# First attention layer's feed-forward: the first gate-and-up tile pair is multiplied from the residual without the norm, and the norm factor and the shift product are applied to its output

## The chip, the cores and the metric

The kernel runs on one core of a Trainium2 chip. Times are device microseconds (us) of one execution. A core has a matrix engine (TensorE, in the rows PE for the matmuls and PEld for the weight loads that overlap them), VectorE (DVE), ScalarE (ACT), GpSimd (POOL) and SyncE (SP), whose queue issues nearly all loads here. Each engine runs its own instructions in order and waits for the others by semaphores. Matmul results go to the 8 PSUM banks of 128 x 512 floats; everything else lives in SBUF.

## The reference, cut to what matters

Two blocks follow each other: a convolution-and-retention block, then two layers of attention (`l` = 0 and 1) over 256 latent tokens and, in layer 0, 256 context tokens as well. The end of layer 0 is what the change touches:

```python
h = h + g_m * y                                    # y: output projection ("wo0")
h = h + g_f * swiglu(modulate(rmsnorm_2(h, norm_ffn[i]), sh_f, sc_f), w_gate_up, w_down)
# modulate(xn, shift, scale) = xn * (1 + scale) + shift
# swiglu(x): g, u = split(x @ w_gate_up); (silu(g) * u) @ w_down
```

The context tokens go through the same with modulation rows of their own. The modulation rows (shift, scale, gate, six sets a layer) are themselves a product, silu(c) @ w + b, with 96 tiles of 128 rows in the two layers.

## The kernel before

Features lie on the partitions: `h`, `y`, `xh`, `xl` are 8 tiles (`KT`, index k) of 128 features by 512 tokens (256 latent, 256 context). A matrix product at nearly float32 precision is made of three matmuls in a reduced float format: high weights times high input, high weights times low input, low weights times high input (`three`, L1154 to L1156). High is the rounded value, low what is left.

**Weights.** They stream in units of 512 KB (128 x 1024 floats) through four slots: SP loads one into `raw` (L410), ACT rounds it into `wh` (`high`, L683), POOL writes the rest into `wl` (`low`, L573). A phase of the model is a row of steps of two units. `wo0` has 4 steps, `gu0` (gate and up of layer 0) has 22, each step giving one pair of tiles, 128 gate features and the 128 up features that belong to them. Below, units 0, 1, 2 ... are those of gu0: step s uses units 2s and 2s+1. A unit can be loaded when the unit four before it has gone through POOL, and rounded when the matmuls of the unit four before it are done (`units_done`).

**The norm between wo0 and gu0.** While wo0 runs, DVE adds each finished pair to `h` (`take_gated`, L1920), ACT squares it (`square_pair`, L740 and L745) and DVE adds the squares up. After the last pair PE sums the squares over the partitions (`column`, L1262), ACT takes the root (L722), DVE the reciprocal (L1708), PE spreads it over the partitions into PSUM bank 4 (`rstd_ps`, L1300), and `modulate` on DVE (L1739, L1747) with `split_shifted` on ACT (L784) makes `xh` and `xl` tile by tile. In three places of this chain `norm_sum` gives PE something to do, the `waiting` tuple: 6, 3 and 26 matmuls on constants whose result nobody reads (`keep_busy`, L1241). gu0's first step waits for each tile k of `xl`.

**After each step of gu0.** ACT takes silu of the gate tile (L960), DVE multiplies by the up tile (`ft`, L1939), which frees the pair's banks (`bank_free`), ACT rounds (`fh`, L964), DVE writes the rest (`fl`, L1943). Pairs use banks 0, 1 and 2, 3 by turns.

**Modulation rows woven into gu0.** Each step also makes two of the remaining modulation rows (`condition`): a 512 KB row block is loaded by SP into one of two slots (`ada_late`, L440), and DVE multiplies it with the two conditioning vectors and sums (L1788, L1791). The vectors stand in PSUM banks 4 to 7 (`csb_late`), where ACT puts them (`condition_to`, L832) once the norm is done. Row r is loaded when row r-2 has been used (`ada_used`), row 0 only when all of `xl` is ready, because its slot lies in `y`. SP takes these loads in one written order with the weights. At the start of gu0 that order is: units 0 to 5, rows 0 and 1, rows 2 and 3, rows 4 and 5, units 6 and 7, rows 6 and 7, unit 8, unit 9, row 8, and so on:

```python
for u_ in ((0, 1, 2, 3, 4, 5), ())[i] if s == 0 else ((), (6, 7))[i] if s == 2 else ():
    load(u0 + u_, (u0 + u_) % SLOTS)
turn = (((), (), (0, 1), (2, 3)), ((), (0, 1), (), (2, 3)))[i][s]
```

The rows of a step are used by DVE ahead of that step's `ft`.

## Time and profile before

| | us |
|---|---|
| median of 3 runs (lowest, highest) | 1417.59 (1414.61, 1417.66) |
| the profiled execution, its own time | 1416.38 |
| its span, first to last instruction | 1414.6 |
| PE matmuls, busy | 1379.5 (98%) |
| POOL, busy | 849.9 (60%) |
| DVE, busy | 744.1 (53%) |
| ACT, busy | 619.5 (44%) |

Times inside the kernel are counted from the span's start. PE is called busy while a matmul is anywhere in its pipeline, so a busy PE can still wait for its weights or run at the lower of its two clocks.

### The profile page before, as it was taken

How to read it: one execution, taken by the hardware profiler on the slowest of the kernel's cores; microseconds unless marked ns; L12 is line 12 of the kernel's file. 1: busy time of each engine (PE TensorE's matmuls, PEld its weight loads, DVE VectorE, ACT ScalarE, POOL GpSimd, SP SyncE). 2: the span in 40 equal slices, each digit the busy share in tenths (PEclk: the TensorE clock that was granted, in tenths of full speed). 3: DMA queues.
4: the chain of work that ended last, by engine and by line, in shares of the span. 5: the costliest groups of instructions: out<-in, count | busy, mean ns of one | idle time of the engine just before them, and what ended most of it. 6: DMA issues, size and time to landing. Idle time of an engine off the chain costs nothing.

```text
span 1414.6 us, 24879 instructions
## 1 busy us (share of the span) xinstructions
PE 1379.5 (98%) x8766; PEld 1221.5 (86%) x8766; DVE 744.1 (53%) x1354; ACT 619.5 (44%) x1001; POOL 849.9 (60%) x424
## 2 busy tenths in 40 slices
PE   9999999999999998899999999999999999999998
PEld 8999999999988877787888888888888788888897
DVE  5986557655535458537555556322614483444411
ACT  6476444445534454524322333222422365555552
POOL 6867888898376465324444444544365443688895
PEclk9999999999999998999999999999999999999999
DMA  7744778885322212114555655543483101455563
GB/s 282 255 136 165 252 274 320 293 302 161 100 90 75 90 61 60 60 60 156 200 180 192 220 179 210 191 151 131 114 228 104 35 30 60 141 186 181 189 209 104
DMA packets 83149, 227.30 MB, mean 161 GB/s; under 512 B 23824, under 2 KB 29200, under 8 KB 82832
## 3 DMA queue, kind: packets, MB, share of 16 engines
q1 hardware_dynamic: 82640, 224.91, 47.4%
q10 hardware_dynamic: 448, 1.57, 0.5%
q8 instruction: 38, 0.62, 0.2%
q14 instruction: 23, 0.19, 0.0%
HBM read 222.26 MB, written 1.05 MB: 158 GB/s over the span
## 4 chain that ended last, share of the span: by engine, by line
PE 42%; issue 32%; POOL 22%; DVE 2%; ACT 1%; DMA 1%; POOLq 0%; DVEq 0%; SPq 0%; ACTq 0%
POOL wl L573 19%; PE ps L1154 8%; PE ps L1156 8%; PE ps L1155 8%; PE ps L1160 6%; PE ps L1161 3%; PE ps L1231 1%; PE ps L1232 1%; PE ps L1233 1%; PE ps L1637 1%; PE ps L1262 1%; PE ps L1558 1%; POOL xhl L593 1%; PE ps L1579 1%; PE ps L1651 1%
## 5 line engine op out<-in xcount | busy, mean ns | idle before, releaser
L573 POOL TENSOR_TENSOR wl<-raw,wh 128x1024 fp32r<-128x1024 f32 x310 | 747.2, 2433 | 495.8 <-ACT wh L683 495.7
L1154 PE MATMUL ps<-xhl,wh 128*128 128x256 f32 (+1 forms) x1344 | 448.2, 333 | 7.1 <-POOL wl L573 2.5
L1155 PE MATMUL ps<-xhl,wh 128*128 128x256 f32 (+1 forms) x1344 | 441.8, 329 | 0.0
L1156 PE MATMUL ps<-xhl,wl 128*128 128x256 f32 (+1 forms) x1344 | 441.8, 329 | 0.0
L683 ACT ACTIVATE wh<-raw 128x1024 fp32r<-128x1024 f32 x310 | 321.3, 1054 | 269.5 <-PE ps L1156 172.6
L1154 PEld LDWEIGHTS ps<-xhl,wh 128*128 128x128 f32 x1344 | 255.6, 190 | 38.8 <-POOL wl L573 5.7
L1156 PEld LDWEIGHTS ps<-xhl,wl 128*128 128x128 f32 x1344 | 255.6, 190 | 22.9
L1155 PEld LDWEIGHTS ps<-xhl,wh 128*128 128x128 f32 x1344 | 255.9, 190 | 21.5
L1154 PE MATMUL ps<-fh,wh 128*128 128x256 f32 (+1 forms) x528 | 168.8, 320 | 0.6 <-POOL wl L573 0.6
L1156 PE MATMUL ps<-fh,wl 128*128 128x256 f32 (+1 forms) x528 | 168.6, 319 | 0.0
L1155 PE MATMUL ps<-fl,wh 128*128 128x256 f32 (+1 forms) x528 | 168.5, 319 | 0.0
L1160 PE MATMUL ps<-xhl,wh 128*128 128x512 f32 x352 | 125.1, 400 | 1.2 <-DVE xhl L1747 0.8
L1920 DVE SCALAR_TENSOR_TENSOR h<-ps,mod,h 128x256 f32<-128x256 f32 x48 | 20.3, 478 | 167.2 <-PE ps L1156 167.2
L1154 PEld LDWEIGHTS ps<-fh,wh 128*128 128x128 f32 x528 | 99.3, 188 | 9.1 <-POOL wl L573 1.0
L1155 PEld LDWEIGHTS ps<-fl,wh 128*128 128x128 f32 x528 | 99.3, 188 | 8.1
L1156 PEld LDWEIGHTS ps<-fh,wl 128*128 128x128 f32 x528 | 99.3, 188 | 8.0
L960 ACT ACTIVATE sil<-ps 128x256 f32<-128x256 f32 (+1 forms) x66 | 30.0, 454 | 157.8 <-PE ps L1156 157.8
L1161 PE MATMUL ps<-xhl,wl 128*128 128x256 f32 x352 | 98.9, 281 | 0.0
L1939 DVE TENSOR_TENSOR ft<-sil,ps 128x256 f32<-128x256 f32 (+1 forms) x66 | 33.7, 510 | 100.9 <-ACT sil L960 100.9
L1943 DVE TENSOR_TENSOR fl<-ft,fh 128x256 f32 (+2 forms) x66 | 58.7, 889 | 49.9 <-ACT fh L964 49.9
L1160 PEld LDWEIGHTS ps<-xhl,wh 128*128 128x128 f32 x352 | 66.1, 188 | 19.0 <-DVE xhl L1747 1.4
L1788 DVE SCALAR_TENSOR_TENSOR unread<-ada_late,ps 128x1024 bf16<-128x1024 f32 x56 | 68.3, 1219 | 14.2 <-DMA ada_late<-wada 8.9
(249 smaller groups left out, 1928.8 us busy)
## 6 DMA issues: line engine op xcount, KB each, us to landing
raw<-wall SPq DMA_DIRECT2D x310, 512.0 KB, 3.8
ada_late<-wada SPq DMA_DIRECT2D x56, 512.0 KB, 3.4
ada<-wada SPq DMA_DIRECT2D x40, 512.0 KB, 5.1
bias<-rpb SPq DMA_DIRECT2D x16, 256.0 KB, 6.1
h<-xin SPq DMA_DIRECT2D x4, 512.0 KB, 5.2
sww<-qk SPq DMA_DIRECT2D x16, 128.0 KB, 2.4
csb<-cond SPq DMA_DIRECT2D x1, 1024.0 KB, 5.7
sw<-u ACTq DMA_DIRECT2D x2, 512.0 KB, 6.4
```

What stands on the lines that cost most here:

```text
L573: nc.gpsimd.tensor_tensor(wl[:, slot, :, :], raw[:, slot, :, :], wh[:, slot, :, :].bitcast(F32), ALU.subtract).then_inc(lo_ready, 1)
L683: nc.scalar.activation(wh[:, slot, :, :], raw[:, slot, :, :], ACT.Copy).then_inc(hi_ready, 1)
L960: nc.scalar.activation(sil[:, j, 0:n], tile_bank(j, 0, n, split), ACT.Silu)\
L1154: nc.tensor.matmul(o, wa, xa, start=start, stop=False, skip_group_check=True)
L1155: nc.tensor.matmul(o, wa, xb, start=False, stop=False, skip_group_check=True)
L1156: return nc.tensor.matmul(o, wb, xa, start=False, stop=stop, skip_group_check=True)
L1160: nc.tensor.matmul(o, wa, xhl[:, :, k, 0:SEQ], start=k == 0, stop=False, skip_group_check=True)
L1161: return nc.tensor.matmul(o[:, SEQ:2 * SEQ], wb, xh[:, k, 0:SEQ], start=False, stop=k == KT - 1, skip_group_check=True)
L1788: V.scalar_tensor_tensor(junk, unit, 1.0, both[0], ALU.mult, ALU.mult, accum_out=mod_flat[:, at_, 0]).then_inc(S("ada_half"), 1)
L1920: ins = V.scalar_tensor_tensor(h[:, k, t], tile_bank(p % 2, o, n)[:, t], mod[:, l, row, c:c + 1], h[:, k, t], ALU.mult, ALU.add)
L1939: V.tensor_tensor(ft[:, j, 0:n], sil[:, j, 0:n], tile_bank(j, 1, n, ph.name in JOINED), ALU.mult)\
L1943: V.tensor_tensor(fl[n][:, f1, :].rearrange("p a b -> p (a b)"), ft[:, j, 0:n], fh[n][:, f1, :].rearrange("p a b -> p (a b)").bitcast(F32) ...
```

## The change

The first step of gu0 no longer reads the normed input. While wo0 runs, ACT and DVE make a second high and low pair `xu` of h * gain * (1 + scale) alone, with the two shift vectors as two more columns (258 columns for each half of the tokens). In place of the constant matmuls of `norm_sum`, PE multiplies the first step's weights with `xu`: 4 of its 16 groups before the sum of the last squares, 1 before the spreading, 11 after it; a group is one 128 x 128 weight tile times both halves of the tokens, six matmuls. The result lies in banks 0, 1 (latent) and 5, 6 (context). Once the norm factor is known, ACT keeps a copy of it in SBUF (`spread`), DVE multiplies the four output tiles by it in PSUM, and the shift's product is added as a bias, in the silu for the gate tile and in DVE's product for the up tile. As banks 5 and 6 are taken, the conditioning vectors are put into PSUM only after this first pair is done, and the rows of step 0 are used after it, right ahead of those of step 1. ACT rounds units 2 and 3 at the end of wo0 and units 4 and 5 at the start of the first pair's work. SP's order of loads is unchanged, and so is layer 1. Branches of the diff that only a second such layer would take are left out here.

```diff
+LED = ("gu0",)
...
+        def led_banks(n, c):
+            return ps[:, 5:7, :] if n == SEQ or c else ps[:, 0:2, :]
...
+                        if ahead:
+                            ahead(j // ph.per_pair - 1)
+                if ahead:
+                    for u_ in range(2 * (ph.step0 + ph.steps) + 2, 2 * (ph.step0 + ph.steps) + 4):
+                        high(u_, u_ // SLOTS + 1, u_ % SLOTS)
                 square_pair(ph, name, n, 3, src)
+                if ahead:
+                    ahead(3)
                 root(name, n)
...
+            def unscaled_high(l, n, p):
+                if p == 0:
+                    shift = mod[:, l, section(l, 3):section(l, 3) + KT, :]
+                    nc.scalar.activation(xu[n][:, 0, :, :, SEQ:SEQ + 2], shift.unsqueeze(2).to_broadcast([P, KT, n // SEQ, 2]),
+                                         ACT.Copy).then_inc(S("xu_high"), 1)
+                for k in (2 * p, 2 * p + 1):
+                    for c in range(n // SEQ):
+                        ins = nc.scalar.activation(xu[n][:, 0, k, c, 0:SEQ], h[:, k, c * SEQ:c * SEQ + SEQ], ACT.Copy,
+                                                   scale=gsc[:, l, 1, k, c:c + 1])
+                    ins.then_inc(S("xu_high"), 1)
...
+                    if between and k in between:
+                        between[k]()
...
+                def first_led():
+                    pair_done(act, ph, 0, 0)
+                    for c in range(n // SEQ):
+                        nc.scalar.activation(led[:, c, :], led_banks(n, c)[:, :, SEQ + c], ACT.Copy).then_inc(S("led_bias"), 1)
+                    u_ = 2 * (ph.step0 + 2)
+                    for u_ in range(u_ + (ph.name in JOINED), u_ + 2):
+                        high(u_, u_ // SLOTS + 1, u_ % SLOTS)
+                    preload(ACT.Silu)
+                    act.wait_ge(S("f_lo"), f0 + 1)
+                    for c in range(n // SEQ):
+                        act.wait_ge(S(f"led_{ph.name}"), c + 1)
+                        ins = nc.scalar.activation(sil[:, 0, c * SEQ:c * SEQ + SEQ], led_banks(n, c)[:, 0, 0:SEQ], ACT.Silu,
+                                                   bias=led[:, c, 0:1])
+                    ins.then_inc(S("silu_ready"), 1)
+                    act.wait_ge(bank_free, ph.pair0 + 3)
+                    nc.scalar.activation(fh[n][:, 0, :], ft[:, 0, 0:n], ACT.Copy).then_inc(S("f_hi"), 1)
+                    if ph.name == "gu0":
+                        condition_to(csb_late)
...
+                if ph.name in LED:
+                    first_led()
+                    body(0, 2, 1)
...
+                def keep_spread():
+                    nc.scalar.activation(spread[n][:], rstd_ps[:, 0:n], ACT.Copy).then_inc(S("spread_kept"), 1)
+                stream_summed(PH[f"wo{l}"], f"f{l}", n, h, (lambda p: unscaled_high(l, n, p)) if led_ahead else None)
+                if led_ahead:
+                    u_ = 2 * (PH["gu1"].step0 + 2)
+                    between = {7: keep_spread}
...
+                if l == 0 and not led_ahead:
                     for half in range(2):
                         condition_to(csb_late, (half,))
...
+            def led_groups(ph, l, n, first, last):
+                for g in range(first, last):
+                    half, o, kk = g // 8, g // 4 % 2, g % 4
+                    if g == 0:
+                        banks_ready(ph, 0, 0)
+                    if g % 8 == 0:
+                        unit_ready(ph, 0, 0, half)
+                    k, slot, cols = HALF * half + kk, (2 * ph.step0 + half) % SLOTS, slice(o * P, o * P + P)
+                    if o == 0:
+                        pe.wait_ge(S("xu_ready"), led_before(l) + k + 2)
+                    for c in range(n // SEQ):
+                        mm = three(led_banks(n, c)[:, o, 0:SEQ + 2], wh[:, slot, kk, cols], wl[:, slot, kk, cols],
+                                   xu[n][:, 0, k, c, :], xu[n][:, 1, k, c, :], k == 0, k == KT - 1)
+                    if g % 8 == 7:
+                        mm.then_inc(units_done, 1)
...
-                                    if fresh and o == 0 and pair == 0:
+                                    if fresh and o == 0 and pair == led and (not led or isinstance(i, int)):
...
+                elif led:
+                    body(0, 1)
+                    with pe.Fori(1, ph.iters) as i:
+                        body(i)
...
-                norm_sum(f"f{l}", n, waiting=(10, 3, 13) if l else (6, 3, 26))
+                if f"gu{l}" in LED:
+                    ends = (0, 5, 7, 16) if l else (0, 4, 5, 16)
+                    norm_sum(f"f{l}", n, waiting=[lambda a=a, b=b: led_groups(PH[f"gu{l}"], l, n, a, b)
+                                                  for a, b in zip(ends, ends[1:])])
...
+            def unscaled_low(l, n, p):
+                def wait():
+                    xu_count[0] += 1
+                    dve.wait_ge(S("xu_high"), xu_count[0])
+                if p == 0:
+                    wait()
+                    shift = mod[:, l, section(l, 3):section(l, 3) + KT, :]
+                    V.tensor_tensor(xu[n][:, 1, :, :, SEQ:SEQ + 2], shift.unsqueeze(2).to_broadcast([P, KT, n // SEQ, 2]),
+                                    xu[n][:, 0, :, :, SEQ:SEQ + 2].bitcast(F32), ALU.subtract).then_inc(S("xu_ready"), 1)
+                for k in (2 * p, 2 * p + 1):
+                    wait()
+                    for c in range(n // SEQ):
+                        ins = V.scalar_tensor_tensor(xu[n][:, 1, k, c, 0:SEQ], h[:, k, c * SEQ:c * SEQ + SEQ],
+                                                     gsc[:, l, 1, k, c:c + 1], xu[n][:, 0, k, c, 0:SEQ].bitcast(F32),
+                                                     ALU.mult, ALU.subtract)
+                    ins.then_inc(S("xu_ready"), 1)
...
+                        if ahead:
+                            unscaled_low(l, n, p - 1)
...
+                if ahead:
+                    unscaled_low(l, n, 3)
...
+                def first_led():
+                    dve.wait_ge(S("f_lo"), f0 + 1)
+                    dve.wait_ge(S("spread_kept"), 2 if n == SEQ and "gu0" in LED else 1)
+                    for c in range(n // SEQ):
+                        dve.wait_ge(S("led_bias"), (2 if n == SEQ and "gu0" in LED else 0) + c + 1)
+                        both = led_banks(n, c)[:, :, 0:SEQ]
+                        V.tensor_tensor(both, both, spread[n][:, c * SEQ:c * SEQ + SEQ].unsqueeze(1).to_broadcast([P, 2, SEQ]),
+                                        ALU.mult).then_inc(S(f"led_{ph.name}"), 1)
+                    dve.wait_ge(S("silu_ready"), f0 + 1)
+                    for c in range(n // SEQ):
+                        t = slice(c * SEQ, c * SEQ + SEQ)
+                        dve.wait_ge(S(f"led_{ph.name}"), c + 1)
+                        ins = V.scalar_tensor_tensor(ft[:, 0, t], led_banks(n, c)[:, 1, 0:SEQ], led[:, c, 1:2], sil[:, 0, t],
+                                                     ALU.add, ALU.mult)
+                    ins.then_inc(bank_free, 1)
+                    dve.wait_ge(S("f_hi"), f0 + 1)
+                    V.tensor_tensor(fl[n][:, 0, :], ft[:, 0, 0:n], fh[n][:, 0, :].bitcast(F32), ALU.subtract)\
+                        .then_inc(S("f_lo"), 1)
+                    condition(ph.name, 0, 0)
...
+                if ph.name in LED:
+                    first_led()
+                    body(0, 1)
+                    with dve.Fori(1, ph.iters) as i:
+                        body(i)
```

## Rows read from the trace of the kernel before

**Rows 1.** Busy time by engine, core 0, two stretches (us; PEclk, DMA share, GB/s last)
```profile
625.00:648.00 23.00, 21.75 (x112) 17.07 (x111) 14.71 (x38) 13.82 (x25) 2.63 (x2) 0.85 0.12 44
...
659.00:670.00 11.00, 11.00 (x50) 9.09 (x50) 7.97 (x14) 3.35 (x4) 4.06 (x3) 1.00 0.74 248
```

**Rows 2.** Timeline of PE from the end of wo0 (start, length, line, operation, count)
```profile
625.00 0.95 PE L1262 MATMUL ps<-ones,y 128*128 128x1 f32 x8
625.80 0.81 PE L1241 MATMUL ps<-ones 128*128 128x256 bf16 x6
626.92 2.53 PE L1262 MATMUL ps<-ones,y 128*128 128x1 f32 x16 [0.30 <-ACT y L740]
...
630.01 1.12 PE L1300 MATMUL ps<-ident,rcol 128*128 128x128 f32 x4
630.92 4.96 PE L1241 MATMUL ps<-ones 128*128 128x256 bf16 x26
...
639.18 0.50 PE L1154 MATMUL ps<-xhl,wh 128*128 128x512 f32 x1 [0.61 <-DVE xhl L1747]
```

**Rows 3.** Busy time and granted clock by microsecond (PEclk: third from the end)
```profile
628.00:629.00 1.00, 1.00 (x7) 1.00 (x6) 0.00 (x0) 0.00 (x0) 0.00 (x0) 0.55 0.00 0
...
634.00:635.00 1.00, 1.00 (x7) 0.71 (x6) 1.00 (x4) 0.58 (x2) 0.00 (x0) 0.54 0.00 0
```

**Rows 4.** Timeline of DVE from the norm to the rows of step 1
```profile
631.17 2.44 DVE L1739 SCALAR_TENSOR_TENSOR y<-h,gsc,ps 128x256 f32<-128x256 f32 x6 [1.21 <-PE ps L1300]
...
641.40 2.46 DVE L1747 SCALAR_TENSOR_TENSOR xhl<-y,mod,xhl 128x256 fp32r<-128x256 f32 x6
647.81 1.22 DVE L1788 SCALAR_TENSOR_TENSOR unread<-ada_late,ps 128x1024 bf16<-128x1024 f32 x1 [3.96 <-DMA ada_late<-wada]
...
651.96 1.22 DVE L1791 SCALAR_TENSOR_TENSOR unread<-ada_late,ps 128x1024 bf16<-128x1024 f32 x1
...
659.68 1.22 DVE L1791 SCALAR_TENSOR_TENSOR unread<-ada_late,ps 128x1024 bf16<-128x1024 f32 x1
```

**Rows 5.** Timeline of SP's loads, same stretch
```profile
643.95 17.36 SPq L440 DMA_DIRECT2D ada_late<-wada  x6
661.36 0.90 SPq L410 DMA_DIRECT2D raw<-wall  x2
```

**Rows 6.** Timeline of ACT around the start of step 3
```profile
666.05 1.06 ACT L683 ACTIVATE wh<-raw 128x1024 fp32r<-128x1024 f32 x1 [3.88 <-DMA raw<-wall]
...
670.22 0.60 ACT L960 ACTIVATE sil<-ps 128x512 f32<-128x512 f32 x1 [1.87 <-PE ps L1156]
```

**Rows 7.** Timeline of POOL, same stretch
```profile
667.19 4.76 POOL L573 TENSOR_TENSOR wl<-raw,wh 128x1024 fp32r<-128x1024 f32 x2 [6.94 <-ACT wh L683]
```

**Rows 8.** Timeline of PE in the earlier gate-and-up phase, 256 columns
```profile
199.73 0.28 PE L1155 MATMUL ps<-xhl,wh 128*128 128x256 f32 x1
199.85 0.28 PE L1156 MATMUL ps<-xhl,wl 128*128 128x256 f32 x1
```

**Rows 9.** Timeline of ACT from the norm's last tile
```profile
641.52 0.91 ACT L784 ACTIVATE xhl<-y,mod 128x256 fp32r<-128x256 f32 x2 [0.66 <-DVE y L1739]
...
644.23 1.00 ACT L832 ACTIVATE ps<-csb 128x1024 f32<-128x1024 f32 x1
645.25 1.28 ACT L716 ACT_TABLE_LOAD   x1
646.54 0.20 ACT L716 ACTIVATE idle<-eps 128x1 f32<-128x1 f32 x1
...
653.82 0.63 ACT L964 ACTIVATE fh<-ft 128x512 fp32r<-128x512 f32 x1 [4.85 <-DVE ft L1939]
```

**Rows 10.** DMA issues, 600 to 720 us (KB each, median us to landing)
```profile
ada_late<-wada SPq DMA_DIRECT2D x17, 512.0 KB, 3.4
```

**Rows 11.** Timeline of PE in wo1's first unit, 256 columns
```profile
1186.93 0.41 PE L1154 MATMUL ps<-xhl,wh 128*128 128x256 f32 x1
1187.15 0.41 PE L1155 MATMUL ps<-xhl,wh 128*128 128x256 f32 x1
```

More of the change, by code:

```diff
@@ L318, in post_tile, with late_tile, led_before @@
             return ps[:, 5 + k % 4 // 2, k % 2 * SEQ:k % 2 * SEQ + SEQ]
+        def late_tile(k):
+            return ps[:, (0, 1, 7)[k % 3], 0:SEQ]
+        def led_banks(n, c):
+            return ps[:, 5:7, :] if n == SEQ or c else ps[:, 0:2, :]
+        def led_before(l):
+            return (KT + 1) * sum(f"gu{m}" in LED for m in range(l))
         ln_sums, ln_ps = ps[:, 5, 0:2], ps[:, 2, 0:SEQ]
@@ L745, in square_pair, with stream_summed @@
                 nc.scalar.activation(new, src, ACT.Square).then_inc(S("sq_new"), 2)
[L747 removed]
+            def stream_summed(ph, name, n, src=None, ahead=None):
                 preload(ACT.Sqrt)
@@ L776, in split, with split_shifted @@
                                          scale=1.0 if scale is None else scale[:, k:k + 1]).then_inc(S("xh_ready"), 1)
-            def split_shifted(count0, l, shift, n):
+            def split_shifted(count0, l, shift, n, src=None, between=None):
                 for k in range(KT):
@@ L783, in split_shifted @@
                         t = slice(c * SEQ, c * SEQ + SEQ)
-                        nc.scalar.activation(xh[:, k, t], y[:, k, t], ACT.Identity,
+                        nc.scalar.activation(xh[:, k, t], src(k) if src else y[:, k, t], ACT.Identity,
                                              bias=mod[:, l, section(l, shift) + k, c:c + 1]).then_inc(S("xh_ready"), 1)
+                    if between and k in between:
+                        between[k]()
             def split_part(count0, l, c, tiles, src):
@@ L946, in gate_up, with body @@
             def gate_up(ph, n, f0):
-                def body(i, ahead=0):
-                    for j in range(2):
+                def first_led():
[16 more added lines that the diff above has]
+                        condition_to(csb_late)
+                def body(i, ahead=0, first=0):
+                    for j in range(first, 2):
                         split = ph.name in JOINED
@@ L966, in body @@
                             high_half(ph, i, j + 1, 1)
-                if ph.name == "gu1":
-                    second_step(ph)
-                if ph.name != "gu0":
-                    preload(ACT.Silu)
-                body(0, 1)
+                if ph.name in LED:
+                    first_led()
+                    body(0, 2, 1)
+                else:
+                    if ph.name == "gu1":
+                        second_step(ph)
+                    if ph.name != "gu0":
+                        preload(ACT.Silu)
+                    body(0, 1)
                 with act.Fori(1, ph.iters) as i:
@@ L1127, in _ @@
                 n = NT if l == 0 else SEQ
-                stream_summed(PH[f"wo{l}"], f"f{l}", n, h)
-                split_shifted((4 + 3 * l) * KT, l, 3, n)
-                if l == 0:
+                led_ahead = f"gu{l}" in LED
+                def keep_spread():
[4 more added lines that the diff above has]
+                    between = {7: keep_spread}
+                    if l:
+                        between[3] = lambda: high(u_, u_ // SLOTS + 1, u_ % SLOTS)
+                    split_shifted((4 + 3 * l) * KT, l, 3, n, late_tile if l else None, between)
+                else:
+                    split_shifted((4 + 3 * l) * KT, l, 3, n)
+                if l == 0 and not led_ahead:
                     for half in range(2):
@@ L1906, in take_wide, with take_gated @@
                                     1.0, None, ALU.mult).then_inc(bank_free, 1)
-            def take_gated(ph, n, l, w, norm):
+            def take_gated(ph, n, l, w, norm, ahead=False):
                 for p in range(4):
@@ L1945, in body @@
                                         ALU.subtract).then_inc(S("f_lo"), 1)
-                run(dve, ph, body, ph.iters - GU_LOOP if ph.name == "gu" else 0)
+                if ph.name in LED:
+                    first_led()
+                    body(0, 1)
+                    with dve.Fori(1, ph.iters) as i:
+                        body(i)
+                else:
+                    run(dve, ph, body, ph.iters - GU_LOOP if ph.name == "gu" else 0)
             def scaled_tile(k):
@@ L2290, in _ @@
                     out_low(1)
-                take_gated(PH[f"wo{l}"], n, l, 0, f"f{l}")
+                take_gated(PH[f"wo{l}"], n, l, 0, f"f{l}", f"gu{l}" in LED)
                 recip(f"f{l}", n)
-                modulate(l, 1, n)
+                modulate(l, 1, n, late_tile if l and "gu1" in LED else None)
                 gate_up(PH[f"gu{l}"], n, FT * (l + 1))
```

31 lines of the change are left out of this document (20 added, 11 removed).

## Prediction

> **What bounds the kernel now.** First come the windows of the stages around the change. The stretch from the end of wo0 to the end of gu0's first step takes 23.0 us at a mean clock of 0.85; in step 2 PE is busy all of its 11.0 us at full clock [rows 1]. So gu0 is bound by PE, and the stretch ahead of it by a chain of short steps. The timeline of PE shows that chain: wo0 ends at 625.0, the sums of squares end at 629.45, the spreading ends at 631.13, and from 630.92 PE multiplies constants while DVE and ACT make the normed tiles; from tile 3 on, at 639.18, PE waits no more [rows 2]. DVE works on these tiles from 631.17 to 641.40 + 2.46 = 643.86, which I call X [rows 4]. What PE does between 625.0 and 639.2 is nearly all for nothing: a step of useful work would fit there.
>
> The second thing to read is SP's queue, because the view of waits names no one there as long as the weights come in time. Six row loads stand ahead of weight units 6 and 7 (those of step 3); the last of them goes out when DVE has used row 3, at 659.68 + 1.22 = 660.90, and unit 6 leaves at 661.36 [rows 4, 5]. ACT gets it at 666.05, POOL has done it at 667.19 + 4.76 / 2 = 669.57 [rows 6, 7]. ACT takes step 2's result at 670.22, so PE, whose matmuls stay some 0.4 us in its pipe, turned to step 3 at about 669.8 [rows 6]. The weights of step 3 come 0.2 us ahead of need: at this place the kernel already stands on two bounds, PE and the queue through the modulation rows. What lets units 6 and 7 go is not PE's progress but DVE's use of rows 0 to 3.
>
> **What the change takes off PE's path.** The constants go, and step 0's work comes in their place: 16 groups of six matmuls of 258 columns, 96 in all. Back to back, 256 columns take 0.12 us [rows 8], so 11.5 us; the two extra columns I take as free (in proportion 0.1 us in all), and the upper end would be the 0.22 us of the low clock [rows 11]. The Trainium skill (TensorE: Matmul & The Clock Gate, Back-to-back issue gap) gives 262 cycles for 256 columns, 0.109 us; the row is slower, and by the page the first four groups would end 0.3 us earlier.
>
> The norm chain. Four groups, 24 x 0.12 = 2.9 us, start at 625.80 where the first constants stood, and the last squares' sums must wait behind them until 628.7 instead of 626.92. They took 2.53 us, most of it at the low clock; eight at full clock took 0.8 us [rows 2], so sixteen take 1.6 to 2.5; with 1.9 the sum is there at 630.6, 1.1 late. The fifth group (0.72 us) replaces three constants that ended at about 630.0, a loss of 0.1 or so, and the spreading may run at full clock this time, a gain of up to half of its 1.12 us [rows 2]. I call the delay d and take 1.0; its lower end is 0.6, its upper end, with all of it at the low clock (24 + 6 matmuls at 0.22 us, 16 sums in 2.5), 3.3. DVE's and ACT's tile work is the same, so X moves to X + d = 644.9.
>
> PE alone. The last 11 groups end at 632.1 + 66 x 0.12 = 640.0; the tiles it then needs are there (tile 3, which was the last that PE waited for, at 639.18 + d). Between 639.18 and 669.8 PE did 135 matmuls of 512 columns, 0.227 us each, 10.9 us a step [rows 2, 6]. Steps 1 and 2 would then end at 662.0, against 669.8 before: 7.8 us to be had, if nothing else is late. The high and low of units 2 and 3 move to the end of wo0 and those of units 4 and 5 to X; all four lie in raw by then, and their rounding is hidden under steps 0 and 1.
>
> Extra work of ACT and DVE. 16 activations and 16 products of 128x256, about 0.41 us each [rows 4, 9], and two small ones for the shift. Three quarters lie under wo0's matmuls, where the engines idle. The last four on ACT lie between its squares and the root, 1.6 us from about 627.6, done at 629.3 ahead of the root at 630.6; DVE's last four end near 630.2, ahead of its reciprocal. I cost them at nothing; without that cover they would be 1.6 us in d.
>
> **What it adds to the other bound.** Rows 0 and 1 were used from 647.81, when they landed [rows 4]. Now they wait for the vectors in PSUM, and those for the whole first pair, which waits for ACT. ACT after its last tile (642.43 + d) has in order: the copy of the spread factor 0.6, two tiny copies 0.3, units 4 and 5 at 1.05 each, the silu table 1.28 + 0.2, silu of two halves 0.9; then DVE two products 0.8; then ACT the rounding 0.63 and the two vectors 2.0 [rows 4, 6, 9]. With handovers of 0.1 and overlaps of as much that is 8.7 us: the vectors stand at 651.1 + d, X + d + 7.3. DVE's own two products by the factor (1.4 us from X + d) lie under ACT's table load.
>
> From there, call it C: two rows take 651.96 + 1.22 - 647.81 = 5.4 us, 2.7 each [rows 4]. Row 2 may load when row 0 has been used (C + 2.7) and takes 3.4 us [rows 10]: it is used from C + 6.1 to C + 8.8. Row 3 leaves at C + 5.4, lands at C + 8.9, is used by C + 11.6. Before, the wait for step 0's product covered these landings; now nothing does. Unit 6 leaves 0.46 us later and is through POOL 8.2 us after that (661.36 to 669.57) [rows 5, 7]: C + 20.3, which is 643.86 + 1.0 + 7.3 + 20.3 = 672.5. Step 3 starts 2.7 us later than before, and PE stands idle from 662.0 to 672.5. The gain is gone, and the chain is longer than the old one. Landing times of 3.2 to 3.9 us instead of 3.4 move this by -0.2 to +0.5, my sum of ACT's steps by 0.5 either way.
>
> Behind it the queue recovers: row 4 is used at C + 16.6 and row 5 at C + 19.3, so units 8 and 9 leave at about C + 20, and unit 8 is ready some 8.5 us later, 2.5 us or more before step 3 ends. After that each step is bound by PE as before, and the delay stays as it is to the end.
>
> The clock. In the stretch of sums and constants the granted clock fell from 1.0 to 0.5 (2.4 to 1.2 GHz) within 628 to 629 and rose within 634 to 635, some 4.0 us after the dense constants began at 630.92 [rows 2, 3]. At the low clock 256 columns take 0.22 us against 0.12 [rows 8, 11], so 45% of such a stretch is lost. A pause of ten us is far longer than those in which it fell there, so step 3 starts at the low clock: 4.0 x 0.45 = 1.8 us, and up to 6.8 x 0.45 = 3.1 if it stays low as long as it did there in all (from 628.1, which a mean of 0.55 over that microsecond gives, to 634.9). The Trainium skill (TensorE: Matmul & The Clock Gate, Why this matters for your kernels) warns of pauses between bursts of matmuls for that reason; the trace agrees [rows 3], and by its factor of two the loss would be 2.0 us.
>
> **Sum.** d 1.0, the longer wait of rows and units 1.7 (2.7 less d), the restart 1.8: +4.5 us. The profiled execution's own 1416.38 becomes 1420.9, the median of 1417.59 becomes 1422.1. A measurement of this kernel can tell about 0.3%, 4.3 us, from no change, so this lies just over that.
>
> **Rivals.**
> The gain comes through (faster): the first step's 7.8 us reach the end, 1409.8. For this unit 6 must leave by 662.0 - 8.2 = 653.8. It left at 661.36 with the old order, and the rows now start later, not earlier; I see nothing that would bring it forward. Each us by which it leaves ahead of 661.4 gives one back, so the point of decision for any gain lies there.
> The pause without the slow clock: the wait is there, the restart costs little: +2.7, 1420.3, no measurable change. For it speaks that d and the landings may each be half a us smaller.
> The norm chain at the low clock: the sums between the groups let the clock fall ahead of the fifth group; d is 3.3, the pause longer: 1417.59 + 4.5 + 2.3 = 1424.4. The dense groups ahead of the sums speak against it; the fall at 628 in the same place speaks for it.
>
> **How the numbers follow.** Forecast 0.55, gain comes through 0.07, no slow clock 0.25, low clock in the norm chain 0.13. Of the forecast's share I give 0.39 to slower by over 0.3% and 0.16 to within it, since its centre is on that bound; the second rival is within it but for 0.02; the third is slower. That makes faster 0.07, same 0.39, slower 0.54. The lower end is the smallest d (0.6), landings 0.2 faster, ACT's steps 0.5 shorter and no restart: 1417.59 + 1.6 = 1419.2, with a little below it for the runs' own spread, 1418.5. The upper end is d 3.3, landings and ACT's steps each 0.5 longer with restart 1.8: +7.8, and most of what a longer restart adds, 1426.3.
>
> **What would show each step.** PE's timeline should have real matmuls from 625.8 to about 640, the last squares' sums at 628.7, step 1 right behind, and a pause of about ten us ahead of step 3, around 662 to 672, with the clock at 0.5 after it; SP's should have unit 6 at about 664, behind six row loads; the vectors should be put into PSUM at about 650 to 652. If step 3 starts at 662 or the sixth row load at 654 or earlier, the queue is not the bound and the prediction is wrong; if a second pause stands ahead of step 4 or 5, it is too small.

## The result, and the profile after

The changed kernel takes 1421.57 us (median of 7 runs, 1419.62 to 1423.23) against 1417.66 of the kernel before on the same chip (7 runs): a ratio of 1.0033, 95% interval 1.0020 to 1.0047. The ratios of this document aren't those of the two medians, which here would be 1.0028. By the medians it is slower by 3.9 us, by the ratio by 4.7; 4.5 were forecast. The profiled execution took 1419.85, its span is 1418.0.

In that execution wo0 ended at 626.54 instead of 625.00 [rows 2], mainly by a stretch of low clock long before the change (0.50 from 372 to 375, where the kernel before had 1.00). So I count from the end of wo0 where I compare.

The stretch after wo0, as in [rows 1], and the pause and what follows it in three pieces, in windows of the changed kernel:

```profile
626.54:649.54 23.00, 23.00 (x162) 21.57 (x161) 17.68 (x44) 15.85 (x33) 5.58 (x3) 1.00 0.10 34
663.00:673.00 10.00, 0.36 (x2) 0.20 (x2) 8.10 (x15) 3.23 (x4) 2.60 (x2) 0.62 0.73 264
673.00:679.00 6.00, 6.00 (x15) 4.65 (x16) 4.79 (x7) 1.95 (x3) 2.37 (x2) 0.50 0.69 253
679.00:690.00 11.00, 11.00 (x50) 9.11 (x49) 3.11 (x6) 2.89 (x5) 4.48 (x2) 1.00 0.50 191
```

The 23 us after wo0 now run at a clock of 1.00 where before it was 0.85, and PE does real work in them. Then it does nothing from 663 to 672.8, and comes back at half clock for 6 us. PE's timeline in the norm (the answer to [rows 2]) and at the pause:

```profile
626.54 0.95 PE L1360 MATMUL ps<-ones,y 128*128 128x1 f32 x8
627.35 0.37 PE L1230 MATMUL ps<-xu,wh 128*128 128x258 f32 x1
...
630.33 1.84 PE L1360 MATMUL ps<-ones,y 128*128 128x1 f32 x16
...
632.83 0.60 PE L1398 MATMUL ps<-ident,rcol 128*128 128x128 f32 x4
...
641.22 0.39 PE L1230 MATMUL ps<-xhl,wh 128*128 128x512 f32 x1
...
662.78 0.39 PE L1232 MATMUL ps<-xhl,wl 128*128 128x512 f32 x1
672.81 0.79 PE L1230 MATMUL ps<-xhl,wh 128*128 128x512 f32 x1 [9.64 <-POOL wl L591]
```

The matmul at 641.22 is the first of step 1, the one at 672.81 the first of step 3. In the kernel before, step 3 begins with the following one, gu0's 145th of 512 columns, and PE doesn't wait ahead of it:

```profile
669.93 0.39 PE L1154 MATMUL ps<-xhl,wh 128*128 128x512 f32 x1
```

So step 3 begins 672.81 - 626.54 = 46.27 us after wo0, before 669.93 - 625.00 = 44.93. The brackets say that the pause of 9.64 us waits for POOL's low part. The wait goes back from there through ACT (answers to [rows 6, 9]), SP [rows 5], DVE [rows 4] and ACT again; in each timeline the bracket names what was waited for:

```profile
650.96 1.96 ACT L871 ACTIVATE ps<-csb 128x1024 f32<-128x1024 f32 x2
652.86 0.57 ACT L1019 ACTIVATE sil<-ps 128x512 f32<-128x512 f32 x1
...
669.27 1.06 ACT L701 ACTIVATE wh<-raw 128x1024 fp32r<-128x1024 f32 x1 [3.52 <-DMA raw<-wall]
...
686.98 0.60 ACT L1019 ACTIVATE sil<-ps 128x512 f32<-128x512 f32 x1 [7.18 <-PE ps L1232]
```

```profile
643.70 2.46 DVE L1871 SCALAR_TENSOR_TENSOR xhl<-y,mod,xhl 128x256 fp32r<-128x256 f32 x6
...
652.95 1.22 DVE L1912 SCALAR_TENSOR_TENSOR unread<-ada_late,ps 128x1024 bf16<-128x1024 f32 x1 [1.17 <-ACT ps L871]
...
663.26 1.22 DVE L1915 SCALAR_TENSOR_TENSOR unread<-ada_late,ps 128x1024 bf16<-128x1024 f32 x1
```

```profile
646.25 18.64 SPq L458 DMA_DIRECT2D ada_late<-wada  x6
664.94 0.90 SPq L428 DMA_DIRECT2D raw<-wall  x2
```

```profile
622.50 2.40 POOL L591 TENSOR_TENSOR wl<-raw,wh 128x1024 fp32r<-128x1024 f32 x1 [3.03 <-ACT wh L701]
627.94 2.40 POOL L591 TENSOR_TENSOR wl<-raw,wh 128x1024 fp32r<-128x1024 f32 x1 [3.04 <-ACT wh L701]
646.36 4.75 POOL L591 TENSOR_TENSOR wl<-raw,wh 128x1024 fp32r<-128x1024 f32 x2 [16.02 <-ACT wh L701]
670.40 4.69 POOL L591 TENSOR_TENSOR wl<-raw,wh 128x1024 fp32r<-128x1024 f32 x2 [19.29 <-ACT wh L701]
```

Read them from the end. POOL waits 19.29 us for ACT, ACT for the load of unit 6, which SP sent at 664.94, right behind six row loads. The sixth of these waited for DVE to use row 3 (663.26 + 1.22 = 664.48), and DVE began with the rows only at 652.95, when ACT had put the vectors into PSUM. POOL's first two rows show what the queue held up: units 2 and 3 were through by 630.3, so two slots of `raw` stood empty for some 34 us while the loads for them stood behind the rows.

For the comparisons below two landmarks do: pair 3's silu (the result of step 3), counted from the end of wo0, and the length of the whole feed-forward, from the end of wo0 to the first sum of the next norm. Both are of the profiled executions, one of each kernel. The time is the median of the runs, and the ratio is taken against the kernel before on the same chip beside it: 1417.12 for kernels 1, 2, 3 and 5, 1416.88 for 4, 6, 8 and 9, 1416.89 for 7 and 10. The intervals are some 2 us wide to either side, so a smaller difference between two kernels of the table isn't shown by the times alone.

| kernel | runs | time | ratio to before, 95% interval | pair 1's silu | pair 3's silu | feed-forward |
|---|---|---|---|---|---|---|
| before | 7 | 1417.66 | | 34.25 | 56.09 | 374.85 |
| after | 7 | 1421.57 | 1.0033 (1.0020 to 1.0047) | 26.32 | 60.44 | 379.69 |
| 1 units first | 10 | 1417.40 | 1.0004 (0.9995 to 1.0014) | 26.31 | 56.49 | 375.75 |
| 2 constants in the pause | 10 | 1418.67 | 1.0023 (1.0009 to 1.0037) | 26.30 | 57.68 | 376.93 |
| 3 before, late rows | 10 | 1418.59 | 1.0013 (1.0003 to 1.0024) | 34.16 | 58.05 | 376.80 |
| 4 rows one step later | 4 | 1528.55 | 1.0794 (1.0771 to 1.0816) | 26.32 | 63.19 | 485.75 |
| 5 loads ahead, rows later | 10 | 1418.79 | 1.0015 (1.0002 to 1.0029) | 26.30 | 47.61 | 376.10 |
| 6 caught up | 6 | 1409.02 | 0.9947 (0.9932 to 0.9961) | 26.30 | 47.66 | 366.92 |
| 7 before, new order | 6 | 1425.21 | 1.0067 (1.0050 to 1.0083) | 37.48 | 62.95 | 382.21 |
| 8 sums first | 6 | 1421.78 | 1.0041 (1.0026 to 1.0056) | 30.91 | 61.12 | 380.38 |
| 9 caught up, sums first | 12 | 1413.89 | 0.9981 (0.9971 to 0.9991) | 30.51 | 52.35 | 371.60 |
| 10 second layer too | 6 | 1406.73 | 0.9928 (0.9913 to 0.9944) | 26.31 | 47.64 | 366.90 |

### The profile page after: what moved, and what is told of

It is laid out like the page before. It is cut to its first block, busy times and chain, and to the rows that moved or that the text cites. A ratio compares the mean times of both kernels' runs of the same rounds, so it can differ in the third digit from the quotient of the medians.

```text
span 1418.0 us, 24900 instructions
## 1 busy us (share of the span) xinstructions
PE 1373.2 (97%) x8779; PEld 1219.7 (86%) x8779; DVE 753.9 (53%) x1374; ACT 625.8 (44%) x1022; POOL 851.0 (60%) x424
## 4 chain that ended last, share of the span: by engine, by line
PE 41%; issue 32%; POOL 22%; DVE 2%; ACT 1%; DMA 1%; POOLq 0%; SPq 0%; DVEq 0%; ACTq 0%
POOL wl L591 19%; PE ps L1230 8%; PE ps L1232 8%; PE ps L1231 7%; PE ps L1236 6%; PE ps L1237 3%; PE ps L1329 1%; PE ps L1330 1%; PE ps L1331 1%; PE ps L1735 1%; PE ps L1656 1%; PE ps L1360 1%; POOL xhl L611 1%; PE ps L1677 1%; PE ps L1749 1%
## 5 line engine op out<-in xcount | busy, mean ns | idle before, releaser
L1232 PE MATMUL ps<-xhl,wl 128*128 128x256 f32 (+1 forms) x1328 | 437.3, 329 | 0.0
L2092 DVE TENSOR_TENSOR fl<-ft,fh 128x256 f32 (+3 forms) x65 | 58.9, 905 | 49.0 <-ACT fh L1023 49.0
```

The costliest lines, as they stand in the source:

```text
L1232: return nc.tensor.matmul(o, wb, xa, start=False, stop=stop, skip_group_check=True)
L2092: V.tensor_tensor(fl[n][:, f1, :].rearrange("p a b -> p (a b)"), ft[:, j, 0:n], fh[n][:, f1, :].rearrange("p a b -> p (a b)").bitcast(F32) ...
```

## The experiments

My theory was the prediction's: the first step's gain comes out of PE, and SP's order of loads, with rows that are used later than before, takes it away in a pause ahead of step 3; the restart at the low clock adds the rest. The rivals: the longer norm chain costs the time, or the new work on ACT and DVE does, or the pause has another cause than the queue.

**1. Units first.** The changed kernel, with units 6 and 7 loaded ahead of the rows:

```diff
-for u_ in ((0, 1, 2, 3, 4, 5), ())[i] if s == 0 else ((), (6, 7))[i] if s == 2 else ():
+for u_ in ((0, 1, 2, 3, 4, 5, 6, 7), ())[i] if s == 0 else ():
```

> The changed kernel, with units 6 and 7 loaded right behind units 0 to 5, ahead of all modulation rows; nothing else moves. If the queue alone holds step 3 back, PE goes on without a pause as soon as the banks of pair 1 are free (665.1 in the trace after, against 672.8): 7.7 us less, and hardly any time at the low clock, some 1411 to 1413. As I read the code ACT rounds units 6 and 7 only behind its part of pair 1, which waits for DVE's use of row 3 as well: ACT at 665.8, POOL done with unit 6 at 669.3, step 3 at 669.4, 3.4 us earlier, still at the low clock: 1418. If the loss is the added work of ACT and DVE or the longer norm chain, nothing changes: 1421.6.

It came to 1417.4, as the second of the three cases has it, and step 3 started at 668.37, 42.8 us after wo0 instead of 46.3. The loads were there; the timeline of ACT shows what was late next:

```profile
664.30 0.63 ACT L1023 ACTIVATE fh<-ft 128x512 fp32r<-128x512 f32 x1 [11.83 <-DVE ft L2088]
664.84 1.99 ACT L701 ACTIVATE wh<-raw 128x1024 fp32r<-128x1024 f32 x2
```

ACT rounds units 6 and 7 only behind its rounding of pair 1, and that waits for DVE's product, ahead of which DVE uses row 3. The rows hold the weights in two ways: by SP's queue and by ACT's order.

**2. Constants in the pause.** The changed kernel, with 60 matmuls of constants on PE ahead of step 3:

```diff
+                        if led and isinstance(i, int) and (i, j) == (1, 1):
+                            keep_busy(60, 2)
...
```

> The changed kernel with 60 matmuls on constants (256 columns, into a bank of step 3 that is free then) between PE's wait for the banks of pair 1 and its wait for unit 6; step 2 of the loop is written out for it. They fill 665.1 to about 671.6 at full clock. Step 3 must start where it did, 46.3 us after the end of wo0, since its weights come no earlier; if the low clock cost 2.9 us there, as the trace after suggests, its matmuls now run at full clock and the time is 1418.7. If the clock is of no account, 1421.6. If it falls in the 2 us ahead of the constants, they take 12 us instead of 6.5 and step 3 is late by 5.

The windows of the pause in this kernel:

```profile
663.00:665.00 2.00, 0.13 (x2) 0.13 (x3) 1.81 (x3) 0.16 (x1) 0.00 (x0) 1.00 0.53 201
665.00:671.00 6.00, 6.00 (x57) 5.38 (x56) 5.04 (x8) 2.09 (x3) 0.77 (x1) 1.00 0.87 300
...
673.00:679.00 6.00, 6.00 (x28) 4.94 (x27) 5.02 (x6) 2.38 (x3) 2.73 (x2) 1.00 0.66 247
```

The weights come as late as before, but the clock stays at 1.00, and the 6 us after the pause hold 28 matmuls instead of 15. Step 3 starts 46.37 us after wo0, 0.1 later than in the changed kernel, and takes 11.03 us instead of 13.89: the restart costs 2.9 us in these two executions, and pair 3's silu comes 2.76 earlier. The time is 1.6 us above that of the kernel before instead of 3.9, but the intervals of the two ratios overlap; the price rests on the traces.

**3. Before, late rows.** The kernel before, with the vectors put into PSUM behind its first pair, and step 0's rows used behind that pair's product; the first pair itself is the old one.

```diff
+                        if ph.name == "gu0" and isinstance(i, int) and j == 0:
+                            condition_to(csb_late)
...
-                        else:
+                        elif not (ph.name == "gu0" and isinstance(i, int) and j == 0):
                             condition(ph.name, i, j)
...
+                        if ph.name == "gu0" and isinstance(i, int) and j == 0:
+                            condition(ph.name, 0, 0)
...
```

> The kernel before with one part of the change alone: the conditioning vectors go into PSUM only after the first pair's result, and the rows of step 0 are used after that pair, right ahead of those of step 1. Step 0 is still multiplied from the normed tiles. By the theory of the queue, rows 0 to 3 are used some 7 us later than before, unit 6 leaves at about 665.5 to 667, step 3 starts 2.5 to 6 us late, and 0 to 2 us are lost at the low clock behind it: 1420.5 to 1425. By the theory of added work the rows are of no account: 1417.7.

It took 0.13% longer, less than I expected. SP sent unit 6 at 663.41 (38.6 us after wo0, before: 36.4 [rows 5]) and PE waited 1.75 us for its low part ahead of step 3:

```profile
671.59 0.50 PE L1155 MATMUL ps<-xhl,wh 128*128 128x512 f32 x1 [1.75 <-POOL wl L573]
```

The kernel before stood on both bounds, as [rows 5, 6] say: rows used 2 us later make the feed-forward 2 us longer there. But its pause is short and the clock stays at 1.00 in it:

```profile
670.00:671.00 1.00, 0.00 (x0) 0.00 (x0) 0.49 (x2) 0.94 (x1) 1.00 (x1) 1.00 0.58 238
```

So the restart, which I had counted in, isn't paid.

**4. Rows one step later.** The changed kernel, where DVE uses each step's rows a whole step later, and SP's order is the old one:

```diff
-                    condition(ph.name, 0, 0)
...
-                            condition(ph.name, i, j)
+                            condition(ph.name, i, j - (ph.name in LED))
...
```

> The changed kernel with VectorE's rows one step later still, and the order of the loads as it was: step 0's rows are applied after pair 1's product instead of ahead of it. By the queue theory every microsecond that rows 0 to 3 are used later is paid in step 3: pair 1's product is at about 654, so rows 0 to 3 are used some 1 to 3 us later, unit 6 leaves as much later, step 3 starts as much later: 1422.5 to 1425. If rows that are used late cost nothing (the pause has another cause), 1421.6 as before.

I expected one longer pause and got one in every step, 107 us in all. The view of waits, from 700 to 860 us:

```profile
ACT wh L701 <- DMA raw<-wall: 121.8, 14, 13.2
POOL wl L591 <- ACT wh L701: 117.8, 13, 13.9
DVE ft L2087 <- ACT sil L1019: 82.7, 10, 9.8
```

ACT's timeline at one of these steps:

```profile
721.28 2.23 ACT L701 ACTIVATE wh<-raw 128x1024 fp32r<-128x1024 f32 x2 [13.21 <-DMA raw<-wall]
723.42 0.58 ACT L1019 ACTIVATE sil<-ps 128x512 f32<-128x512 f32 x1
```

The ring closes: ACT waits for a unit, the unit stands behind row loads, those wait for a slot that DVE frees behind a product, and the product waits for a silu, which ACT takes only behind its rounding of that unit. PE isn't in the ring: the silu's row has no wait for it, since PE had done with that pair some 6 us earlier. Steps came 16 to 17 us apart instead of 10.9. So the position of a row's use against the loads isn't a cost of a few us but the feed of the whole loop; the old order leaves no slack for it.

**5. Loads ahead, rows later.** As the fourth, and SP loads units up to four ahead of the rows that it had put them behind (units 8 and 9 ahead of step 1's rows, and so on).

```diff
-    for u_ in ((0, 1, 2, 3, 4, 5), ())[i] if s == 0 else ((), (6, 7))[i] if s == 2 else ():
+    for u_ in ((0, 1, 2, 3, 4, 5, 6, 7), (8, 9))[i] if s == 0 else ((), (10, 11))[i] if s == 2 else ():
...
+                                load(i * n + (u0 + s + n), (u0 + s) % SLOTS, i * n + (u0 + s + n))
...
```

> The changed kernel with two edits: weights are taken up to four units ahead of the modulation rows in SP's order, and DVE uses the rows of each step of gu0 one step later, ahead of the next step's product. By the theory of the queue there is no pause left: step 3 starts when step 2 ends, near 663, and the 7.9 us by which step 1's result was early reach the end: 1417.7 - 7.9 = 1409.8, faster than before by 0.55%. By the theory of added work or of the norm chain the time stays near 1421.6. If the later rows only move the pause to step 4 or 5, it lies between.

The first half of this was right: no pause ahead of step 3, and pair 20's silu 8.5 us ahead of the kernel before (232.58 against 241.06 after wo0). Then the last pair came late, and the time was 1418.79. ACT's and SP's timelines at the end of gu0:

```profile
861.52 0.63 ACT L1028 ACTIVATE fh<-ft 128x512 f32 x1 [0.92 <-DVE ft L2092]
873.46 1.06 ACT L706 ACTIVATE wh<-raw 128x1024 fp32r<-128x1024 f32 x1 [11.31 <-DMA raw<-wall]
```

```profile
843.94 24.68 SPq L458 DMA_DIRECT2D ada_late<-wada  x6
868.96 0.94 SPq L428 DMA_DIRECT2D raw<-wall  x2
```

The same pause, at the other end: dn0's first units stand behind the last rows, which DVE now uses a step later. What was moved to the end of the loop came back there.

**6. Caught up.** The changed kernel, with SP's order and DVE's rows changed for the first steps only, and in their old places from step 4 on:

```diff
-    for u_ in ((0, 1, 2, 3, 4, 5), ())[i] if s == 0 else ((), (6, 7))[i] if s == 2 else ():
+    for u_ in ((0, 1, 2, 3, 4, 5, 6, 7), (8, 9), (10, 11))[i] if s == 0 else ():
...
-    turn = (((), (), (0, 1), (2, 3)), ((), (0, 1), (), (2, 3)))[i][s]
+    turn = (((), (), (0, 1), (2, 3)), ((), (0, 1), (), (2, 3)), ((), (0,), (1,), (2, 3)))[i][s]
...
-                    condition(ph.name, 0, 0)
...
+                        elif ph.name in LED and isinstance(i, int):
+                            for step in {(0, 1): (0,), (1, 0): (1,), (1, 1): (2, 3)}[i, j]:
+                                condition(ph.name, step // 2, step % 2)
...
```

> The changed kernel with its feed caught up to where TensorE now stands: SyncE loads units 0 to 7, then rows 0 to 3, units 8 and 9, rows 4 to 7, units 10 and 11, rows 8 to 11, and from there in the old order; VectorE applies step 0's rows ahead of pair 1's product, step 1's ahead of pair 2's, those of steps 2 and 3 ahead of pair 3's, and is then in its old place, so that dn0's loads stand where they did. If the pause is the queue's (a rounded weight waits for a load, which waits behind rows that are used late), steps 1 to 3 follow each other without idle time at the full clock, pair 3's silu comes about 8 us earlier than before (48 us after the last tile of wo0 instead of 56.1), pair 20's 8 to 8.5 earlier, and dn0 keeps it: 1417.1 - 8.3, about 1409. If the longer norm chain is what costs, or the work itself, the time stays at that of the changed kernel, about 1421.5; if the pause only moves further back, 1416 to 1419.

It is 1409.02: 7.9 us faster than the kernel before, where the changed one was 3.9 slower. SP's timeline and the windows from the end of wo0 on:

```profile
624.01 5.77 SPq L428 DMA_DIRECT2D raw<-wall  x2
645.34 12.13 SPq L458 DMA_DIRECT2D ada_late<-wada  x4
```

```profile
625.63:665.00 39.37, 39.37 (x234) 35.10 (x233) 30.85 (x65) 22.16 (x42) 11.94 (x5) 1.00 0.34 115
665.00:700.00 35.00, 35.00 (x157) 28.96 (x156) 25.87 (x42) 12.11 (x15) 16.06 (x7) 1.00 0.64 226
```

PE is busy without a gap at full clock, units 6 and 7 leave at 624 to 630 when their slots come free, and the feed-forward is 7.93 us shorter than before. The added work of ACT and DVE and the longer norm chain are all still in this kernel, so neither of them is what cost.

That pair 1's silu is 7.93 earlier as well is chance. PE begins step 1 8.49 us earlier than before (14.68 us after wo0 instead of 23.17), but ACT takes that pair's silu only behind the two vectors (652.86 in the changed kernel, with no wait in its row). Step 3 begins 8.46 earlier (36.47 instead of 44.93) and pair 3's silu comes 8.43 earlier. The down projection dn0 behind gu0 then takes 123.46 us instead of 122.96, spread evenly over its 528 matmuls. It does so in the changed kernel too, and in the seventh, which has the old first pair, but not in the third, which is built from the kernel before. What makes it wasn't tested.

**7. Before, new order.** To see whose gain that is: the sixth kernel's order of loads in the kernel before, with its old first pair and its rows where they were (the sixth kernel with `LED = ()`).

> The kernel before, with its norm, its fillers and its use of the rows as they were, and only SyncE's new order of loads from the caught-up kernel (units 0 to 7, rows 0 to 3, units 8 and 9, rows 4 to 7, units 10 and 11, rows 8 to 11, then as before). Before, no step of gu0 waits for a weight, so an earlier weight buys nothing: 1417, no change, and pair 3's silu at 56.1 after the last tile of wo0. Then the 8 us of the caught-up kernel belong to the changed first pair, and the order only lets them through. If the order were the gain by itself, about 1409.

It is 8.3 us slower, which neither theory had. SP's and DVE's timelines:

```profile
604.40 47.86 SPq L428 DMA_DIRECT2D raw<-wall  x6
652.39 10.17 SPq L458 DMA_DIRECT2D ada_late<-wada  x4
```

```profile
656.83 1.22 DVE L1913 SCALAR_TENSOR_TENSOR unread<-ada_late,ps 128x1024 bf16<-128x1024 f32 x1 [11.24 <-DMA ada_late<-wada]
```

And PE's, ahead of step 2:

```profile
666.90 0.79 PE L1231 MATMUL ps<-xhl,wh 128*128 128x512 f32 x1 [5.97 <-POOL wl L592]
```

Here POOL has units 2 and 3 done only at 648.5 and 651.9, so units 6 and 7 wait for their slots until then, the rows stand behind them, DVE waits 11.24 us for the first row, and step 0's product waits behind it. ACT rounds units 4 and 5 only behind its rounding of that product, so PE waits 5.97 us for the low part of unit 4. So the order alone isn't the gain. The old order suited the old first pair and the new order suits the new one; each is a loss with the other.

**8 and 9. Sums first.** The changed kernel, and the caught-up one, with all sums of the last squares and the spreading ahead of the first pair's products. This takes the 24 products away that stand ahead of the sums.

```diff
-                    ends = (0, 5, 7, 16) if l else (0, 4, 5, 16)
+                    ends = (0, 5, 7, 16) if l else (0, 0, 0, 16)
```

> The changed kernel with its old order of loads, but all sums of the last squares and the spreading ahead of the first pair's products. The vectors and with them the rows come 0.8 to 1.1 us earlier, unit 6 leaves SyncE as much earlier, and step 3 starts as much earlier; the pause stays about as long: 1420.5 against 1421.6, if the queue sets step 3. If the time were set by the products themselves, no change.

> The caught-up kernel, and in the norm all sums of the last squares and the spreading go to TensorE ahead of the first pair's products, instead of after 24 of them. The 24 products stood ahead of the sums for 3.0 us at most, and the measured delay of the norm chain is 0.8: step 1 and what follows come 0.8 to 1.1 us earlier than in the caught-up kernel, about 1408, if TensorE's clock stays full in the sums; where the clock falls in the wait ahead of them, the gain is lost, and the time is that of the caught-up kernel or up to 2 us more.

The norm chain became 0.42 us shorter (in the eighth kernel DVE's tiles end 19.20 us after wo0 instead of 19.62), and pair 1's silu came 4.2 to 4.6 us later. PE's timeline in the eighth kernel, and its windows by microsecond:

```profile
627.64 1.95 PE L1360 MATMUL ps<-ones,y 128*128 128x1 f32 x16 [0.94 <-ACT y L758]
631.11 1.11 PE L1398 MATMUL ps<-ident,rcol 128*128 128x128 f32 x4 [1.52 <-DVE rcol L1811]
631.88 0.56 PE L1230 MATMUL ps<-xu,wh 128*128 128x258 f32 x1
```

```profile
629.00:630.00 1.00, 0.58 (x6) 0.50 (x5) 0.90 (x2) 1.00 (x4) 0.50 (x1) 0.82 0.00 0
630.00:631.00 1.00, 0.00 (x0) 0.00 (x0) 1.00 (x4) 0.02 (x1) 0.00 (x0) 0.50 0.00 0
...
636.00:637.00 1.00, 1.00 (x9) 1.00 (x8) 1.00 (x4) 0.69 (x2) 0.00 (x0) 0.76 0.00 0
```

Two waits of 0.94 and 1.52 us come into the open, and the first pair's products then run at half clock until 636. In the caught-up kernel, where PE is the bound, this costs 4.7 us of the feed-forward (4.9 in the time). In the changed kernel it costs 0.7, and that by chance. ACT's part of the first pair now waits for PE, unit 6 leaves 1.5 us later and step 3 starts 1.9 later (48.19 after wo0), but the low clock behind the pause lasts 3.5 us instead of 6.2. My expectation of 0.8 to 1.1 us to be gained was wrong: I had priced the chain and not PE's waits in it.

**10. Second layer too.** The caught-up kernel, with gu1's first pair made in the same way:

```diff
-LED = ("gu0",)
+LED = ("gu0", "gu1")
```

> The caught-up kernel, and the second layer's first pair (gu1) is also multiplied from the un-normed residual in place of its fillers. gu1 has no rows of the conditioning on VectorE between its products, so no load stands behind rows there; its step is 5.5 us of TensorE against 4.8 us of GpSimd's low parts (two of 2.4). If late rows are what took the gain in gu0, gu1 keeps most of its saved step without any change of the feed: 3 to 5 us, 1404 to 1406. If GpSimd, 83% busy in that stage, can't get ahead by a step, the weights come no earlier: 1408 to 1409. If its wait has an idle stretch with the clock at half after it, 1410 to 1412.

By the medians it is 2.3 us faster than the caught-up kernel and 10.2 faster than before: the lowest of all, and less than expected. The intervals of the two ratios overlap, so the 2.3 are hardly clear of the runs' spread. PE's timeline shows a wait of 2.08 us ahead of the sums there (1208.45, for ACT's squares), with a mean clock of 0.65 in 1208 to 1212. I haven't tried to fill that wait, and in the profiled executions alone the last stage is shorter by 0.35 us only, so how much of the 2.3 belongs to gu1 stays open.

## Why the prediction was right

**The two bounds.** The prediction rests on weights that come 0.2 us ahead of need at step 3 [rows 5, 6, 7]; by PE's row it is 0.4 (669.93 against 669.57). The third experiment shows that bound in the kernel before, and the first, fifth and sixth in the changed one. The point of decision was that unit 6 leave by 653.8. That isn't enough: in the first experiment it left near 624, but step 3 came only 3.5 us earlier, since ACT rounds units 6 and 7 behind its rounding of pair 1, which waits for the rows as well. The prediction had this bound by the queue and not by ACT's order. In the caught-up kernel, where both are moved, the rival of the gain that comes through is met: 7.9 us faster, against its 7.8.

**PE alone.** 7.8 us were forecast, and 8.46 were to be had at step 3. The prediction's own terms make 640.0 + 2 x 10.9 = 661.8 and not 662.0; the first pair's products ended 14.68 us after wo0 instead of 15.0; and step 3 began at 669.93 before, not 669.8. That the rival's number is met to 0.1 us is luck: dn0 takes 0.50 of the gain back.

**The norm chain.** d was taken as 1.0 and is 0.76: DVE's tiles end 646.16 - 626.54 = 19.62 us after wo0 instead of 643.86 - 625.00 = 18.86 [rows 4]. The 24 dense products kept the clock at 1.00, and the sums took 1.84 us, where I had 1.9. The work added to ACT and DVE cost nothing here, as forecast: ACT had done with it at 630.7 and waited 1.54 us for PE's sums before the root. The third rival's fall of the clock didn't come; the eighth and ninth kernels show that it is there as soon as the products no longer stand ahead.

**Vectors, rows, unit 6.** The vectors were in PSUM 6.79 us after DVE's last tile (7.3 forecast), rows 0 to 3 used 11.53 after that (11.6), unit 6 sent 0.46 later (0.46) and its step started 7.87 after that (8.2 to the end of POOL's work). Step 3 started 1.34 late (46.27 instead of 44.93), not 2.7. The term is mis-sized by 1.4, of which d is 0.24, ACT's steps 0.5, the way from SP to PE 0.33, the rows 0.07, the start of step 3 before 0.13, and rounding the rest.

**The clock.** The restart was taken as 1.8, up to 3.1. Step 3's result came 4.35 us late, so the restart is 4.35 - 1.34 = 3.0, and the second experiment takes 2.9 of it away. PE worked at the low clock from 672.8 to 679.0, 6.2 us, and not the 4.0 for which I had taken the case of [rows 3]; the prediction's upper end was the right one in this execution. In others it wasn't: behind the pause of the first kernel the low clock lasted 5.1 us and step 3 took 13.43, behind that of the eighth 3.5 us and 12.66, against 10.88 at full clock, so the restart cost 2.6 and 1.8 there. The Trainium skill (TensorE: Matmul & The Clock Gate, Why this matters for your kernels) warns of idle gaps between bursts of matmuls; the second experiment agrees, with 2.9 us for a gap of 10. In [rows 3], which the prediction names for it, the clock fell in sums of one column behind a wait of 0.30 us; a pause of that kind is first seen in the changed kernel.

So the mechanism was right, and two terms were off in opposite directions: 0.76 + 0.58 + 3.01 = 4.35 us at step 3, against 1.0 + 1.7 + 1.8 = 4.5. That the sums lie so near each other is luck. After step 3 each step took 10.9 us and the delay stayed: pair 21's silu is 4.35 late as well. dn0 adds 0.50, which no term had, so the feed-forward is 4.84 longer. The profiled execution is only 3.5 slower because of other stages: +1.54 ahead of the change and -2.93 in the last stage (below).

**What is not settled.** Whether the caught-up feed leaves something to be had in the next steps wasn't tried: PE is busy from the end of wo0 to 992 in it. The 0.50 us of dn0 have no cause yet.

## What to carry to other kernels

When work on the bounding engine is pulled ahead, ask what lets its next inputs go: here it wasn't that engine's progress but another's use of a side stream in the same queue, and the gain of 8 us became a loss of 4 until the order of loads and the place of the rows were moved along with the work, which gave the 8 us back. Moving the loads alone wasn't enough, since ACT's order held the weights too. An order of loads written out by hand belongs to one schedule; test it in both, since the new order with the old schedule lost 8 us too. Short waits of the matrix engine can cost more in the clock behind them than in themselves, so useful work is best put into them rather than behind them.

## What the runs showed of the hardware that was not expected

- In the norm of the eighth kernel the granted clock fell at 629.6, behind a wait of 0.94 us and 1.95 us of sums of one column, as the wait of 1.52 us began. In the ninth it fell at 629.9, while PE was still busy with the sums, ahead of the second wait:

```profile
628.83 2.59 PE L1361 MATMUL ps<-ones,y 128*128 128x1 f32 x16 [0.94 <-ACT y L759]
```

  In both it stayed at 0.50 for 6.8 us. The 1.75 us wait between matmuls of 512 columns in the third kernel left it at 1.00. The length of one wait doesn't tell by itself.
- Behind pauses of 6 to 10 us ahead of step 2 or 3, PE worked at the low clock for 3.5 us (eighth kernel), 3.6 (seventh), 5.1 (first) and 6.2 (changed) before it rose, so the price of a restart isn't one number.
- The last stage of the kernel, whose code is the same in all but the tenth, takes one of two lengths. Its windows, in the changed kernel:

```profile
1216.40:1408.18 191.78, 190.07 (x1274) 172.52 (x1273) 67.79 (x97) 102.27 (x149) 161.31 (x66) 1.00 0.50 172
```

  and in the kernel before, at the same clock:

```profile
1210.02:1404.73 194.71, 193.02 (x1275) 174.33 (x1273) 67.75 (x97) 102.30 (x149) 160.81 (x66) 1.00 0.52 170
```

  Six profiled executions took 191.8 us there and five 194.0 to 194.7; each step of gu1 takes 5.55 us in the changed kernel and 5.65 in the kernel before. Each execution is of another kernel. The median time less the feed-forward's length lies between 1041.4 and 1043.0 in all eleven, without a step of 2.9 between the two groups, which speaks for a difference between executions and not between kernels, but no kernel was profiled twice. What decides it I don't know; it is as much as some of the differences above, which is why the feed-forward's length stands beside each time.
